# A causal depthwise convolution moved from GpSimd to ScalarE and VectorE, in tiles of 128x70

## The diff under test

Tap 0 is done by ScalarE as four activations of 128x70 with the tap as scale, right behind the copy to `ext` and the copy of the two history columns, which moves to ScalarE too. Taps 1 and 2 are done by VectorE as four multiply-adds of 128x70 each, after the fourth pair's split of the up stage (the sixth for chunk 0). The bias goes into gelu, which becomes four activations of 128x70. GpSimd keeps only the load of `gain_last`.

```diff
                     .then_inc(free(("gT", c)), 1)
+                act.activation(ext[:, :, 0:2], conv_state[:, CT * c:CT * c + CT], ACT.Copy)
+                act.drain()
+                for t in range(CT):
+                    act.activation(conv[:, t], ext[:, t, 0:ROWS], ACT.Copy, scale=conv_par[:, CT * c + t, 0:1])
                 act.drain().then_inc(ext_ready, 1)
 
             def gelu(c):
                 act.wait_ge(conv_done, c + 1)
-                act.activation(conv[:, :, :], conv[:, :, :], ACT.Gelu_apprx_tanh).then_inc(gelu_done, 1)
+                for t in range(CT):
+                    ins = act.activation(conv[:, t], conv[:, t], ACT.Gelu_apprx_tanh, bias=conv_par[:, CT * c + t, 3:4])
+                ins.then_inc(gelu_done, 1)
...
+            def convolve(c):
+
+                dve.wait_ge(ext_ready, c + 1)
+                for tap in (1, 2):
+                    for t in range(CT):
+                        dve.scalar_tensor_tensor(conv[:, t], ext[:, t, tap:tap + ROWS], conv_par[:, CT * c + t, tap:tap + 1],
+                                                 conv[:, t], ALU.mult, ALU.add)
+                    done_taps = dve.drain()
+                done_taps.then_inc(conv_done, 1)
...
                     split_lo(s + RING)
                     s += 1
+                    if stage == "up" and i == (5 if c == 0 else 3):
+                        convolve(c)
...
-            pool.wait_ge(h2_ready, KT // 2)
-            convolution_history(0)
-            for c in range(NCH):
...
-                pool.wait_ge(ext_ready, c + 1)
-                if c >= 1:
-                    pool.wait_ge(f_ready, c)
...
-                pool.tensor_tensor(conv[:, :, :], ext[:, :, 0:ROWS], parameter(0), ALU.mult)
-                for tap in (1, 2):
-                    pool.tensor_tensor(f_buf[:, :, :], ext[:, :, tap:tap + ROWS], parameter(tap), ALU.mult)
-                    pool.drain()
-                    pool.tensor_tensor(conv[:, :, :], conv[:, :, :], f_buf[:, :, :], ALU.add)
-                    pool.drain()
-                pool.tensor_tensor(conv[:, :, :], conv[:, :, :], parameter(3), ALU.add)
-                pool.drain().then_inc(conv_done, 1)
-                if c + 1 < NCH:
-                    convolution_history(c + 1)
+            pool.wait_ge(pair_used, a_done)
+            pool.dma_start(gain_last[:, :], gains[:, 1]).then_inc(gain_in, 16)
```

More of the change, by code:

```diff
@@ L1493, in _ @@
             pool.dma_start(x_res[:, :], x_own[0:ROWS]).then_inc(own_again, 16)
-            def convolution_history(c):
-                pool.tensor_copy(ext[:, :, 0:2], conv_state[:, CT * c:CT * c + CT])
-                pool.drain()
-            pool.wait_ge(h2_ready, KT // 2)
-            convolution_history(0)
-            for c in range(NCH):
-                if c == NCH - 1:
-                    pool.wait_ge(pair_used, a_done)
-                    pool.dma_start(gain_last[:, :], gains[:, 1]).then_inc(gain_in, 16)
-                pool.wait_ge(ext_ready, c + 1)
-                if c >= 1:
-                    pool.wait_ge(f_ready, c)
-                def parameter(tap):
-                    return conv_par[:, CT * c:CT * c + CT, tap:tap + 1].to_broadcast([P, CT, ROWS])
-                pool.tensor_tensor(conv[:, :, :], ext[:, :, 0:ROWS], parameter(0), ALU.mult)
-                for tap in (1, 2):
-                    pool.tensor_tensor(f_buf[:, :, :], ext[:, :, tap:tap + ROWS], parameter(tap), ALU.mult)
-                    pool.drain()
-                    pool.tensor_tensor(conv[:, :, :], conv[:, :, :], f_buf[:, :, :], ALU.add)
-                    pool.drain()
-                pool.tensor_tensor(conv[:, :, :], conv[:, :, :], parameter(3), ALU.add)
-                pool.drain().then_inc(conv_done, 1)
-                if c + 1 < NCH:
-                    convolution_history(c + 1)
+            pool.wait_ge(pair_used, a_done)
+            pool.dma_start(gain_last[:, :], gains[:, 1]).then_inc(gain_in, 16)
             pool.wait_ge(pool_stored, 48)
```

## The computation

```python
def conv_ffn(h, conv_hist, w_gate, w_up, conv_w, conv_b, w_down):
    L = h.shape[1]
    gt = h @ w_gate
    ext = jnp.concatenate([conv_hist.astype(gt.dtype), gt], axis=1)
    c = conv_b
    for j in range(CONV_W):
        c = c + ext[:, j:j + L] * conv_w[j]
    f = jax.nn.gelu(c, approximate=True) * (h @ w_up)
    return f @ w_down, ext[:, L:]
```

## Where the time went without the edit

| | us |
|---|---|
| time, median of 3 runs | 759.62 (758.39 to 759.73) |
| profiled execution, its own time | 758.2 |
| its span on the slowest core | 756.3 |
| TensorE busy | 725.4 (96%) |
| VectorE busy | 552.4 (73%) |
| ScalarE busy | 471.2 (62%) |
| GpSimd busy | 172.1 (23%) |

### Profiler output for the unedited kernel

How to read it: one execution, slowest core, us unless ns; L and a number is a source line. 1 busy time by engine, 2 the same in 40 slices (tenths; PEclk the granted TensorE clock), 3 DMA queues, 4 the chain that set the end, 5 groups by cost and what they waited for, 6 DMA issues and landing times.

```text
span 756.3 us, 10070 instructions; the slowest of 8 cores (750.0 to 756.3 us)
## 1 busy us (share of the span) xinstructions
PE 725.4 (96%) x3604; PEld 472.4 (62%) x3604; DVE 552.4 (73%) x600; ACT 471.2 (62%) x597; POOL 172.1 (23%) x165
## 2 busy tenths in 40 slices
PE   5999999999999999998899999999999999999995
PEld 4677776877766667774455566665656556665553
DVE  4944259333572145878899989999898989999896
ACT  6912137433373233677778777787877787787774
POOL 0004218042114200000044140504132240505040
PEclk9999999999999997999999999999999999999999
DMA  8972729499878999799999999999999999999992
GB/s 248 321 191 70 223 86 288 150 294 340 219 221 254 334 332 326 227 277 328 337 316 334 326 333 334 327 340 320 333 335 320 336 311 346 319 334 338 316 340 72
DMA packets 59432, 215.43 MB, mean 285 GB/s; under 512 B 7085, under 2 KB 7085, under 8 KB 59046
## 3 DMA queue, kind: packets, MB, share of 16 engines
q1 hardware_dynamic: 53848, 194.49, 79.9%
q0 software_dynamic: 5392, 20.29, 8.5%
q10 hardware_dynamic: 144, 0.02, 0.0%
HBM read 213.43 MB, written 1.34 MB: 284 GB/s over the span
## 4 chain that ended last, share of the span: by engine, by line
PE 78%; DVE 9%; DMA 6%; DVEq 3%; ACT 2%; issue 1%; ACTq 1%; SPq 0%
PE ps L524 23%; PE ps L526 22%; PE ps L525 22%; DVE w_lo L1094 6%; DMA h_reg<-pairs 5%; PE ps L557 2%; ACT w_hi L837 1%; PE ps L689 1%; PE ps L757 1%; PE ps L615 1%; PE ps L646 1%; PE ps L770 1%; DVEq L1382 1%; PE ps L791 1%; DMA w_raw<-pairs 1%
## 5 line engine op out<-in xcount | busy, mean ns | idle before, releaser
L1094 DVE TENSOR_TENSOR w_lo<-w_raw,w_hi 128x1024 fp32r<-128x1024 f32 x143 | 179.5, 1272 | 132.2 <-ACT w_hi L837 128.8
L837 ACT ACTIVATE w_hi<-w_raw 128x1024 fp32r<-128x1024 f32 x143 | 150.3, 1057 | 146.0 <-PE ps L526 141.6
L524 PE MATMUL ps<-w_hi,h_hi 128*70 128x512 f32 x352 | 140.1, 398 | 3.6 <-DVEq L412 2.3
L524 PE MATMUL ps<-w_hi,hT 128*128 128x512 f32 (+1 forms) x320 | 129.2, 404 | 11.2 <-DVE w_lo L1094 11.2
L526 PE MATMUL ps<-w_hi,h_lo 128*70 128x512 f32 x352 | 139.2, 395 | 0.0
L525 PE MATMUL ps<-w_lo,h_hi 128*70 128x512 f32 x352 | 138.7, 394 | 0.0
L526 PE MATMUL ps<-w_hi,hT 128*128 128x512 f32 (+1 forms) x320 | 126.7, 396 | 0.0
L525 PE MATMUL ps<-w_lo,hT 128*128 128x512 f32 (+1 forms) x320 | 126.4, 395 | 0.0
L1094 DVE TENSOR_TENSOR w_lo<-h_reg,w_hi 128x1024 fp32r<-128x1024 f32 x84 | 107.5, 1301 | 14.5 <-ACT w_hi L837 12.9
L837 ACT ACTIVATE w_hi<-h_reg 128x1024 fp32r<-128x1024 f32 x84 | 88.4, 1058 | 25.0 <-PE ps L526 19.6
L1094 DVE TENSOR_TENSOR w_lo<-region_a,w_hi 128x1024 fp32r<-128x1024 f32 x64 | 80.0, 1269 | 6.7 <-ACT w_hi L837 4.9
(11 more groups left out here) (205 smaller groups left out, 875.0 us busy)
## 6 DMA issues: line engine op xcount, KB each, us to landing
w_raw<-pairs SPq DMA_DIRECT2D x143, 512.0 KB, 11.7
h_reg<-pairs SPq DMA_DIRECT2D x84, 512.0 KB, 17.7
region_a<-pairs SPq DMA_DIRECT2D x64, 512.0 KB, 17.9
region_k<-pairs SPq DMA_DIRECT2D x37, 512.0 KB, 16.7
region_v<-pairs SPq DMA_DIRECT2D x32, 512.0 KB, 18.0
region_a<-xT SPq DMA_DIRECT2D x7, 516.0 KB, 15.3
wp<-w_pool POOLq DMA_DIRECT2D x1, 1024.0 KB, 5.8
cst<-consts SPq DMA_DIRECT2D x1, 807.0 KB, 22.5
```

The source lines that it names most:

```text
L524: pe.matmul(out, hi, w[0], start=first, stop=False)
L837: act.activation(w_hi[:, s % RING], slot, ACT.Copy).then_inc(hi_ready, 1)
L1094: dve.tensor_tensor(w_lo[:, s % RING], raw(s), w_hi[:, s % RING].bitcast(F32), ALU.subtract).then_inc(lo_ready, 1)
```

## Measured

Change in run time: +2.0%.

| | before | after |
|---|---|---|
| median, us | 759.24 (758.39 to 759.73, 4 runs) | 773.65 (773.40 to 774.05, 4 runs) |
| ratio to before | | 1.0197, 95% interval 1.0184 to 1.0210 |
| span of the profiled execution, slowest core | 756.3 | 772.2 |
| TensorE / VectorE / ScalarE / GpSimd busy, us | 725.4 / 552.4 / 471.2 / 172.1 | 727.7 / 549.6 / 487.3 / 64.6 |

What follows compares the result with a forecast made beforehand. TensorE bounds the feed-forward chunks, fed through the weight ring by ScalarE and VectorE. Net 1.5 + 2.3 - 1.9 = 1.9 us a chunk; eleven chunks give 21 us, so 759.6 + 21 = 780 us, range 764 to 790.

Steps and rivals of the forecast that it cites:

- the ring's lead of four pairs: Feed-forward chunks: TensorE runs without pause, four weight pairs ahead of the ring ScalarE and VectorE fill; longer hold-ups stop it.
- ScalarE's part: Up stage: history copy, two drains and four 128x70 activations at about 0.3 us add some 1.5 us before the next split.
- VectorE's part: Up stage: eight 128x70 operations at up to 0.285 us and two drains add 2.0 to 2.5 us between two splits.
- GpSimd's slow-down of the splits: Four VectorE splits: 1.7 us each beside GpSimd, 1.23 alone; removing its passes gives back about 1.9 us a chunk.
- the chain of waits: Every chunk: from the transposed gate's copy through its split and three VectorE splits to the eviction of up, TensorE waiting.
- The lead: Weight ring after the bursts: recovers only about 0.15 us a pair, refilled before the next chunk but returning nothing.
- Four gelus for one at nothing: Later in the chunk, where ScalarE has room: four gelus in place of one cost nothing.
- The other way, 755 us: Ring's lead swallows both bursts, VectorE is freed of GpSimd, waits before up's transposes vanish: 755 us; chance of faster 0.10.
- waits ahead of the transposes of up: TensorE before the transposes of up: about 0.4 us a chunk, which vanish in the faster case.

## Afterwards

### Why the prediction was right in sign, and too high in size

The forecast was 780 us (764 to 790), slower by 21 us; measured were 773.65 us, slower by 14.4. The main cause is this: ScalarE and VectorE prepare the weights for TensorE in a ring, some pairs ahead. The change puts two bursts of other work in a row on them, and together these are longer than the spare time of the ring, so that TensorE stands still for 1.4 to 1.5 us in each chunk from 1 on.

Terms are judged by the time from one chunk to the next, on core 4: 34.09 us before, 35.60 after, and 33.74 with the convolution left out of the kernel before, which is the chunk without a burst and without GpSimd.

- **That TensorE is the bound and lives on the ring's lead of four pairs: right.** A burst longer than what the lead has left shows as a wait of TensorE at the first pair of the down stage, 1.49 us in the chunk shown. With the same operations in small portions, placed one to four splits later, the kernel took 757.79 us, 1.0021 times the kernel before (755.96 us beside that run). So the bursts are the cause, and not the amount of work. The block at a later place without portions was not run.
- **ScalarE's part, put at 1.5 us: about right.** The high part behind the copy to `ext` starts 1.48 us after that copy ends (592.15 to 593.63), where it was 0.17 us in the kernel before (546.19 to 546.36): 1.3 us are added. Leaving out tap 0 and its drain alone gave back 1.20 us a chunk (759.08 us).
- **VectorE's part, put at 2.0 to 2.5 us: too high by 0.4 us a chunk.** Eight operations of 128x70 with two drains hold the next split up for 1.90 us (595.96 to 597.86). One of them is 285 ns in the record, as forecast, but they overlap, so eight take 1.86 us. Without them the kernel took 756.57 us, 1.0006 times the kernel before.
- **GpSimd's slow-down of the splits as a credit of 1.9 us a chunk: wrong, the step that failed.** Splits did fall from about 1.30 to 1.22 us on average, and from 1.7 to 1.2 us beside the old passes. But with the convolution left out of the kernel before, a chunk was only 0.35 us shorter and the time did not move (ratio 0.9998, 0.9982 to 1.0015): this slow-down had been hidden by the lead. The prediction said that the chain of waits runs through these splits in every chunk; it did in three of 11, and the chunk that it had read was one of them.
- **The lead was named and then left out of the sum: the second half of the same step.** The added bursts are 1.3 + 1.9 = 3.2 us. Measured from 33.74 us a chunk pays 1.86 of them, so the lead takes about 1.35. That is an estimate, and other runs fit it: with VectorE's burst alone (2.0 us with what was left on ScalarE) a chunk paid 0.66, and with ScalarE's 1.3 us alone it paid 0.09. The right sum is 1.3 + 1.9 - 1.35 - 0.35 = 1.5 us, and the forecast one 1.5 + 2.3 - 1.9 = 1.9. The credit of 1.9 stood where a lead of 1.35 and a gain of 0.35 belong; they come near each other because the old passes had used up nearly all of the lead. The prediction did not work that out, so the nearness of this term is luck.
- **GpSimd's slow-down does cost time beside the new bursts.** With six passes a chunk put back on GpSimd, on a tile of its own, the kernel took 803.3 us against 755.85 of the kernel before, and the wait of TensorE grew from 1.5 to 3.0 us. What it is worth depends on what else stands on the lead.
- **Four gelus for one at nothing: the trace agrees.** They take 1.07 us on ScalarE behind the stall, and TensorE has no wait in that stretch.
- **Not foreseen:** in chunk 0 the wait of 2.13 us was followed by matmuls at the lower clock, 1.2 GHz, which cost about 1.5 us more; and the end of the kernel became 1.8 us shorter, where the splits no longer waited for weight loads. The eight stretches from chunk 2 to chunk 10 account for 12.1 of the 14.2 us on core 4.
- **The other way, 755 us, in which the lead takes both bursts:** it takes either of them nearly or wholly, but not both. Its waits ahead of the transposes of up, read as 0.4 us a chunk, were 2.4 us in all 11 chunks.

The Trainium skill's page "SBUF — State Buffer", under "Who interferes with whom", says that a VectorE instruction with two SBUF inputs contends with a GpSimd instruction that reads SBUF. The traces agree: with GpSimd kept busy the multiply-adds took 439 ns on average and not 285. The Trainium skill's page "VectorE: DVE Perf Modes", in the section on the TRN2 errata, says that each instruction that reads SBUF pays a fixed latency, so that many small tiles pay it many times; this case agrees, with 285 ns for 70 columns against 1221 for 1024.

### What to carry to other kernels

Where an engine feeds another through a ring, price a piece of work by the longest stretch in which it keeps the feeder away, less the lead that the ring has left there, and add up the bursts of all engines on that path; the feeder's free share over the whole stage says nothing about it. A slow-down that the lead hides is worth nothing when it is removed, and costs time once something else has used the lead up. Small operations put behind several successive splits, in place of all behind one, cost 0.2% here where the block cost 2.0%; part of that may be their later place.

### What the hardware showed that was not expected

- A wait of TensorE of 2.13 us in chunk 0 was followed by some 3.5 us at the lower clock (granted 0.58 over the 4 us behind it), while waits of 1.5 us in the later chunks left it at 1.00, and one of 0.99 us in chunk 0 did too. With waits of 2.8 to 3 us, GpSimd kept busy, it fell behind eight of ten on core 2 (0.50 granted from 655 to 659 us) and not behind the other two (1.00 from 617 to 621 us).
- GpSimd slows VectorE's small operations as well as its splits: eight multiply-adds of 128x70 took 3.29 us beside GpSimd and 1.86 alone, and two splits of 128x1024 took 3.41 us beside the old passes and 2.36 alone.
- The weight loads stand close beside TensorE as a bound: with a chunk at 33.74 us in place of 34.09 the cores had 6.5 to 12.5 us of waits for loads near the end, against 0.0 to 9.6, and the time was no shorter.
